# A two-layer hybrid trunk: the RWKV inversion in 32x32 products, and key products, key norms and the second scan in new places of the linear-attention state loop

**Profiler page.** The page is one execution under the profiler, slowest core; times in us unless marked ns, Lnnn a source line. Parts: engine busy times, 40 slices in busy tenths (PEclk is TensorE's granted clock), DMA queues, the critical chain, the costliest instruction groups (busy, mean ns, idle before and its releaser), DMA issues.

```text
span 2040.6 us, 37381 instructions
## 1 busy us (share of the span) xinstructions
PE 1923.5 (94%) x16214; PEld 1732.5 (85%) x16214; DVE 1038.2 (51%) x1623; ACT 712.0 (35%) x1192; POOL 34.4 (2%) x69
## 2 busy tenths in 40 slices
PE   6999999998889899999999999999988889999996
PEld 5899997986669769999989999989766787899996
DVE  2333335655566685333364333466446748633336
ACT  3222223445532343222252222245463324422221
POOL 0000000000000001000000000000000000000000
PEclk8999999999989999999999999999988799999998
DMA  7733336333661045333344333323244003433320
GB/s 323 294 123 125 127 129 238 113 115 124 247 279 70 26 165 182 129 124 123 124 165 145 123 123 123 127 81 124 104 166 178 3 4 122 170 124 123 123 103 31
DMA packets 41472, 277.71 MB, mean 136 GB/s; under 512 B 4778, under 2 KB 6810, under 8 KB 9344
## 3 DMA queue, kind: packets, MB, share of 16 engines
q1 hardware_dynamic: 35424, 255.34, 34.6%
q0 software_dynamic: 3312, 16.91, 2.1%
q10 hardware_dynamic: 2608, 3.56, 0.5%
HBM read 269.22 MB, written 3.41 MB: 134 GB/s over the span
## 4 chain that ended last, share of the span: by engine, by line
PE 82%; DVE 11%; ACT 3%; issue 2%; DMA 1%; ACTq 0%; SPq 0%; POOL 0%; DVEq 0%; POOLq 0%
PE bank L981 17%; PE bank L916 17%; PE bank L920 16%; PE bank L919 16%; PE bank L756 3%; PE bank L1369 1%; PE bank L1358 1%; PE bank L1376 1%; DVE ring_r L2158 1%; PE bank L765 1%; DVE ln_stat L2177 1%; DVE x L2175 1%; PE bank L837 1%; DVE arena L2168 1%; DMA ring<-weights 1%
## 5 line engine op out<-in xcount | busy, mean ns | idle before, releaser
L2158 DVE TENSOR_TENSOR ring_r<-ring,arena_r 128x1024 fp32r<-128x1024 f32 x328 | 387.8, 1222 | 703.7 <-ACT arena_r L1647 703.1
L916 PE MATMUL bank<-arena_r 128*128 128x384 f32 (+3 forms) x2056 | 698.7, 340 | 13.1 <-DVE arena_r L2207 10.8
L920 PE MATMUL bank<-arena_r,ring_r 128*128 128x384 f32 (+2 forms) x1816 | 603.3, 332 | 0.0
L919 PE MATMUL bank<-arena_r 128*128 128x384 f32 (+2 forms) x1816 | 601.5, 331 | 0.0
L916 PEld LDWEIGHTS bank<-arena_r 128*128 128x128 f32 x2056 | 389.9, 190 | 35.6 <-issue 19.4
L1647 ACT ACTIVATE arena_r<-ring 128x1024 fp32r<-128x1024 f32 x340 | 340.3, 1052 | 137.8 <-PE bank L920 136.6
L919 PEld LDWEIGHTS bank<-arena_r 128*128 128x128 f32 x1816 | 342.2, 188 | 3.5
L920 PEld LDWEIGHTS bank<-arena_r,ring_r 128*128 128x128 f32 x1816 | 342.2, 188 | 0.0
L981 PE MATMUL bank<-arena_r 128*128 128x512 f32 x1128 | 310.9, 393 | 0.3 <-issue 0.3
L1778 ACT ACTIVATE arena<-bank 128x384 f32<-128x384 f32 x88 | 43.3, 492 | 736.1 <-PE bank L920 736.1
L981 PEld LDWEIGHTS bank<-arena_r 128*128 128x128 f32 x1128 | 210.7, 188 | 42.2 <-issue 1.2
(11 more groups left out here) (293 smaller groups left out, 1834.9 us busy)
## 6 DMA issues: line engine op xcount, KB each, us to landing
ring<-weights SPq DMA_DIRECT2D x242, 1024.0 KB, 4.9
lnrow<-ln_in POOLq DMA_DIRECT2D x6, 1024.0 KB, 5.9
const<-consts POOLq DMA_DIRECT2D x1, 2211.0 KB, 9.5
arena<-gate POOLq DMA_DIRECT2D x4, 385.0 KB, 8.0
x<-x_in ACTq DMA_DIRECT2D x1, 1536.0 KB, 13.7
rows<-row_in POOLq DMA_DIRECT2D x2, 704.0 KB, 10.4
par<-par_in POOLq DMA_DIRECT2D x2, 662.5 KB, 7.6
y_out<-x SPq DMA_DIRECT2D x2, 512.0 KB, 2.6
```

What stands on the lines that cost most here:

```text
L916: mm = pe.matmul(out, w_h, h_h, start=start, stop=False, skip_group_check=True)
L919: pe.matmul(out, w_h, h_l, start=False, stop=False, skip_group_check=True)
L920: return pe.matmul(out, w_l, h_h, start=False, stop=stop, skip_group_check=True)
L2158: ve.tensor_tensor(low_unit((l, name), u) if out is None else out, raw, place.bitcast(F32), ALU.subtract).then_inc(w_ready, 1)
```

**Starting point.**

- time, median of 3 runs (lowest, highest): 2048.72 us (2044.47, 2058.74)
- profiled execution: its time, its span: 2042.87 us, 2040.6 us
- TensorE, VectorE, ScalarE busy over the span: 94%, 51%, 35%
- chain that ended last: TensorE, VectorE, ScalarE: 82%, 11%, 3%
- of that chain, the inversion's three product lines L1369, L1358, L1376: 1.4%, 1.3%, 1.1%
- TensorE busy, granted clock, 566 to 584 us (state loop, layer 0): 11.20 of 18 us, 0.90
- the same, 624 to 664 us (inversion, layer 0): 39.74 of 40 us, 1.00
- the same, 1578 to 1608 us (between the two, layer 1): 20.18 of 30 us, 0.56
- the same, 1608 to 1648 us (inversion, layer 1): 39.50 of 40 us, 1.00

**Reference program.**

```python
kk = heads(k * lp['rw_k_k'])
kk = kk / jnp.maximum(jnp.sqrt(jnp.sum(jnp.square(kk), -1, keepdims=True)), 1e-12)
...
def step(s, inp):
    r_t, w_t, k_t, v_t, kk_t, a_t = inp
    sa = jnp.einsum('bhvk,bhk->bhv', s, kk_t)
    s = (s * w_t[:, :, None, :] - sa[..., None] * (kk_t * a_t)[:, :, None, :]
         + v_t[..., None] * k_t[:, :, None, :])
    y = jnp.einsum('bhvk,bhk->bhv', s, r_t)
    return s, y
```

```python
s = (jnp.exp(b_last[:, :, 0, :])[..., None] * s
     + jnp.einsum('bhsd,bhse->bhde', kc * jnp.exp(b_last - b), vc))
```

**Change tried.** The inversion: at levels 1 to 4 each 64x64x64 product becomes two products of the 32x32 blocks on the diagonal, with only those 16 of the 32 columns that the mask keeps. At level 5 a product is one 32x32x32 product of the off-diagonal block.

The state loop: on TensorE the sum of the squared keys moves from the third step to ahead of the second, and the spread of the inverse norms from behind the loop to ahead of the third step. On ScalarE the root moves from the third step to the second. On VectorE the small key products, the squares, a copy of the end decays and the keys of direction 0 go ahead of the first state merge; state merges, gains and norms are interleaved anew; the sums of steps two and three go behind the scan. Two operands of the state merge move to memory of their own.

```diff
@@ TensorE, GLA state loop
-                            if i == 2:
+                            if i == 1:
                                 pe.wait_ge(squares, 1)
...
                                 mm.then_inc(norm_mm, 1)
+                            elif i == 2:
+                                pe.wait_ge(norm_inv, 1)
+                                for k in range(2):
+                                    for g in range(GROUPS):
+                                        o, width = pcol(g) - 1, P + 1 if g == 0 else P
+                                        for par in range(2):
+                                            n = 4 * g + 2 * k + par
+                                            mm = pe.matmul(ps[6 + k][64 * par:64 * par + 64, o:o + width],
+                                                           kk_norm[:, n:n + 1].to_broadcast([P, 64]), const[:, 0:width],
+                                                           start=True, stop=True)
+                                mm.then_inc(norm_wide, 1)
...
-                        pe.wait_ge(norm_inv, 1)
-                        for i in range(2):
...
-                        mm.then_inc(norm_wide, 1)
@@ TensorE, inversion
+                        def side(t, w, upper):
+                            return t.rearrange("p (n s w) -> p n s w", s=2, w=w)[:, :, upper, :]
+                        def level_products(v, g, bank, kind):
+                            w = 1 << v
+                            for d in range(2):
+                                for h, _, _, c in heads_chunks():
+                                    o = 64 * (4 * d + h)
+                                    x0, x1, low = xz[:, 0, g, d, h, :], xz[:, 1, g, d, h, :], am[:, g, d, h, :]
+                                    got, to = wsb[:, g, o:o + 64], ps[bank][:, o:o + 64]
+                                    if w == 32:
+                                        far = slice(64 * c + 32 * (1 - d), 64 * c + 32 * (1 - d) + 32)
+                                        near = slice(64 * c + 32 * d, 64 * c + 32 * d + 32)
+                                        rows, cols = slice(32 * d, 32 * d + 32), slice(32 * (1 - d), 32 * (1 - d) + 32)
+                                        if kind == "lx":
+                                            mm = pe.matmul(to[near, cols], low[far, rows], x0[far, cols], start=True, stop=True)
+                                        else:
+                                            mm = pe.matmul(to[near, cols], x1[near, rows], got[near, cols], start=True, stop=True)
+                                        continue
+                                    for e in range(2):
+                                        k, m = slice(64 * c + 32 * e, 64 * c + 32 * e + 32), slice(32 * e, 32 * e + 32)
+                                        if kind == "lx":
+                                            mm = pe.matmul(side(to[k, m], w, 1 - d), low[k, m], side(x0[k, m], w, 1 - d),
+                                                           start=True, stop=True)
+                                        elif kind == "xlx0":
+                                            mm = pe.matmul(side(to[k, m], w, 1 - d), x1[k, m], side(got[k, m], w, 1 - d),
+                                                           start=True, stop=True)
+                                        else:
+                                            mm = pe.matmul(side(to[k, m], w, d), got[k, m], side(x1[k, m], w, d),
+                                                           start=True, stop=True)
+                            return mm
...
-                                for d in range(2):
-                                    for h, _, _, c in heads_chunks():
-                                        k, o = slice(64 * c, 64 * c + 64), 64 * (4 * d + h)
-                                        mm = pe.matmul(ps[LX_BANK[g]][k, o:o + 64], am[k, g, d, h, :], xz[k, 0, g, d, h, :],
-                                                       start=True, stop=True)
-                                mm.then_inc(lx_mm, 1)
+                                level_products(v, g, LX_BANK[g], "lx").then_inc(lx_mm, 1)
...
+                                level_products(v, g, XLX_BANK[g], "xlx0").then_inc(xlx0_mm, 1)
...
+                                    level_products(v, g, LX_BANK[g], "xlx1").then_inc(xlx1_mm, 1)
@@ ScalarE, state loop
+                            if i == 1:
+                                sc.wait_ge(norm_sq, 1)
+                                sc.activation(kk_norm, kk_norm, ACT.Sqrt).then_inc(norm_root, 1)
...
-                            if i == GROUPS - 1:
-                                sc.wait_ge(norm_sq, 1)
-                                sc.activation(kk_norm, kk_norm, ACT.Sqrt).then_inc(norm_root, 1)
@@ VectorE, state loop
-                        state(0, 0)
-                        state(0, 1)
                         own.step(ve.tensor_scalar(ka1, prm("k_a"), -1.0, 1.0, ALU.mult, ALU.add))
...
                         ve.tensor_tensor(high[:, :, WIN], kk[:, :, WIN], kk[:, :, WIN], ALU.mult).then_inc(squares, 1)
-                        state(1, 0)
-                        state(1, 1)
+                        for d in range(2):
+                            end = P * ORDER[d][1] + (P - 1 if d == 0 else 0)
+                            own.step(ve.tensor_copy(gla_end_decay[:, d:d + 1], g_e0[:, d, end:end + 1]))
+                        own.settle()
+                        ve.wait_ge(gla_keysT, 2)
+                        keys(0)
+                        state(0, 0)
                         ve.wait_ge(att_std, 1)
                         own.link(ve.reciprocal(diff_ss, diff_ss))
                         gained(range(6))
-                        summed(0)
+                        state(0, 1)
                         ve.wait_ge(norm_mm, 1)
                         ve.tensor_scalar(kk_norm, ps[6][:, 0:12], 1e-24, None, ALU.max).then_inc(norm_sq, 1)
                         gained(range(6, GROUPS * HEADS))
-                        ve.wait_ge(gla_state, 4)
-                        keys(0)
-                        summed(1)
                         ve.wait_ge(norm_root, 1)
                         ve.reciprocal(kk_norm, kk_norm).then_inc(norm_inv, 1)
-                        summed(2)
-                        own.settle()
-                        ve.tensor_scalar(gla_ss, gla_ss, 1.0 / 64, NORM_EPS, ALU.mult, ALU.add).then_inc(gla_var, 1)
+                        summed(0)
+                        state(1, 0)
+                        state(1, 1)
                         ve.wait_ge(norm_wide, 1)
...
+                        summed(1)
+                        summed(2)
                         own.settle()
+                        ve.tensor_scalar(gla_ss, gla_ss, 1.0 / 64, NORM_EPS, ALU.mult, ALU.add).then_inc(gla_var, 1)
                         ve.tensor_tensor(sw[1][:, :, WIN], high[:, :, WIN], sw[1][:, :, WIN], ALU.subtract).then_inc(cum_ready, 1)
```

More of the change, by code:

```diff
@@ L423, in trunk_kernel @@
         g_klt = g_dist
+        g_got = wad[:, :, :].rearrange("p k n -> p (k n)").rearrange("p (d n) -> p d n", d=2)
         first_dist = wad[:, :, :].rearrange("p k n -> p (k n)")[:, P:P + TOK]
@@ L527, in trunk_kernel @@
         bonus = small[:, 136:160]
+        gla_end_decay = small[:, 160:162]
         first_bias = small[:, 192:216]
@@ L1365, in rwkv_units @@
                                     pe.wait_ge(xz_ready, g + 1)
[L1366 to L1371, removed]
-                                if v < RW_LEVELS - 1:
[L1373 to L1378, removed]
+                                level_products(v, g, XLX_BANK[g], "xlx0").then_inc(xlx0_mm, 1)
+                                if v < RW_LEVELS - 1:
+                                    level_products(v, g, LX_BANK[g], "xlx1").then_inc(xlx1_mm, 1)
                         def by_token(bank, src, g, done):
@@ L2532, in state @@
                             else:
-                                end = P * ORDER[d][i] + (P - 1 if d == 0 else 0)
-                                got = g_kl[:, d, 0:GLA_W]
+                                got = g_got[:, d, :]
                                 own.link(ve.tensor_tensor(got, ps[4 + d][:, 0:GLA_W], con("gla_blk"), ALU.mult))
-                                ve.scalar_tensor_tensor(g_st[:, d, 1, :], g_st[:, d, 1, :], g_e0[:, d, end:end + 1],
+                                ve.scalar_tensor_tensor(g_st[:, d, 1, :], g_st[:, d, 1, :], gla_end_decay[:, d:d + 1],
                                                         got, ALU.mult, ALU.add).then_inc(gla_state, 1)
```

**After the run.** Run time went up by 2.6%.

The changed kernel took 2103.39 us (median of 4 runs, 2091.21 to 2112.70) against 2051.14 us for the kernel before: a ratio of 1.0257, 95% interval 1.0205 to 1.0309. It is slower by some 52 us.

| stretch | before, us | after, us | difference |
|---|---|---|---|
| start to the transposed GLA keys, layer 0 | 565.7 | 567.7 | +2.0 |
| state loop and what follows, to the first product of the inversion, layer 0 | 58.6 | 53.0 | -5.5 |
| inversion, layer 0 | 39.9 | 68.3 | +28.4 |
| next 13 us of TensorE's work, layer 0 | 13.6 | 15.8 | +2.2 |
| from there to layer 1's transposed GLA keys | 882.7 | 887.0 | +4.3 |

The account below looks back on a forecast made before the run. The prediction took TensorE to set the inversion's pace and to wait for inverse norms in the state loop. Savings of 18 us and 10 us summed to 28 us, giving 2021 us, range 1997 to 2054.

Parts of the forecast that it names:

- 12 to 16 ns each: RWKV inversion: a small 32x32x32 product costs 12 to 16 ns against 29 ns, as read in the attention loop.
- -18 was forecast: RWKV inversion: at 12 ns a product, a level falls from 8.4 to 6.7 us; some 9 us per layer, 18 in all.
- The forecast's way to the other side: RWKV inversion: small products halve TensorE's clock, about 23 ns each, levels 13 us, kernel near 2072 us; slower given 0.11.
- The bound by VectorE: RWKV inversion: a level can't fall under VectorE's merges, 4.4 us, plus the wait at the turn of a level.
- Some 5 us sooner per layer, 10 in all: State loop: with key products and norms moved, what follows TensorE's 6.16 us wait starts 5 us sooner per layer, 10 in all.

**Why the prediction was wrong.**

The prediction was 2021 us, 28 us faster, with 1997 to 2054 as its range; the kernel got some 52 us slower. One term carries the miss.

- **The step that failed: "12 to 16 ns each" for a small product.** It was read off a burst of 48 products of 32x32x32 that the kernel before ran within 0.76 us, and its low end, 12 ns, was used for 2,496 of them. At its high end the forecast gain is already a loss: 64 products at 16 ns take 1.02 us, and the 32 that they replace took 0.93. In a burst the small products did start every 13 ns on the mean even at half clock (60 in 0.80 us), so the array could do what was forecast. But over the stage they came at 68.3 us / 2,496 = 27.4 ns: behind every 128 products with their weight loads, 256 instructions, TensorE stood idle for 0.8 to 2.5 us, waiting for the next instructions. A product of 64x64x64 had cost 29.2 ns. The change nearly doubled the instructions and so bought next to nothing per instruction: the inversion went from 40 to 68 us in each layer, +56.6 us where -18 was forecast.
- **The main cause is the number of TensorE's instructions in the inversion, which arrive no faster than 256 in some 3.5 us.** With the products put back to whole 64x64 blocks and the rest of the change kept, the kernel took 2038.88 us against 2050.01 for the kernel before, ratio 0.9938. With as many instructions as in the change but four times the columns in each, the inversion stayed at 71.2 us at a granted clock of 0.94; with half the instructions for the same columns, at a clock of 0.56, it took 38.9 us. Time followed the count in both, and neither the columns nor the clock.
- **What makes them late is in the trace.** Each of the 38 idle times of the two inversions ends 1.2 to 1.6 us after a packet of 16,384 bytes of the instruction queue has landed, one packet to 256 instructions; the small products used up such a block in 1.9 us, and the next came 3.3 to 4.0 us after the one before. The Trainium skill's section "Instruction fetch mechanics" of "Runtime: NRT & Kernel Launch" gives the block size, and calls the crossing mostly hidden; it is hidden at 29.2 ns a pair, where 128 pairs take 3.73 us, and not at 13 ns. Why a packet starts only 1.0 to 1.6 us after TensorE has set off on the block before it, no run shows.
- **The forecast's way to the other side, a clock at half and a kernel near 2072 us, came about in the clock but was not the cause.** The granted clock fell from 1.00 to 0.54 and 0.52 in the inversions, after the idle times had begun. The result on the slower side so looked like the named way and was another: with four times the columns and as many instructions the clock was 0.94 and the inversion still took 71.2 us. Idle time alone did not bring the clock down either, for it was nearly the same there, 29.6 us against 30.1; why it fell with the narrow products and hardly with the wide ones stays open. What the low clock can have cost lies behind the inversion, where TensorE's next 13.6 us took 15.8 and 15.0 us before the clock was back, some 3.6 us in all.
- **The bound by VectorE was never met.** Six merges of 0.73 us, 4.4 us a level, were read rightly but decided nothing: with TensorE at 27.4 ns a product the merges waited for TensorE, as before.
- **The state loop went as forecast.** "Some 5 us sooner per layer, 10 in all" measured 5.5 and 6.2 us, and TensorE's wait of 6.16 us for the inverse norms went down to 0.33 us. In layer 0 TensorE came to the first of the modulation products nearly 5 us sooner (582.71 against 587.58 us in the two timelines) and then waited for weights: the chain holds 10.16 us of a ring load there. Whether that wait took part of the gain, no run shows.

**What to carry to other kernels.**

Count the instructions before the columns: when a product is cut into smaller ones, ask for how long in a row TensorE will run them, and compare 128 weight-load-and-product pairs with the 3.5 us that 256 instructions took to come in this kernel. A pace read from a short burst holds for a burst; take the pace of a long stretch for a long stage. Idle time that the profile calls "issue" and that comes back every 256 instructions points to the instruction queue: lay its packets beside the idle times. A low granted clock beside idle time need not be its cause; a run that brings the clock back without changing the count tells.

**What the runs showed of the hardware that was not expected.**

- TensorE's instructions came at no more than 256 per some 3.5 us (13.7 ns each) over a long stretch, in packets of 16,384 bytes, each on its way for about 1 us and followed 1.2 to 1.6 us later by the end of an idle time of 0.8 to 2.5 us that the profile calls "issue". In layer 0's burst of 624.71 to 626.08 us, at a granted clock of 1.00 until 625.79 us, the 128 pairs took 1.37 us and the idle time behind them was the longer for it (2.46 us): 3.83 us together, where the bursts at 0.50 made it 3.46 to 3.74 us later in the stage.
- 64x64 blocks in two positions of the array cost 29.2 ns a pair with 64 columns as with 32, at full clock: half the columns saved nothing (39.52 against 39.55 us).
- Four 32x32 positions in turn started a pair every 13 ns on the mean at half clock (60 in 0.80 us); two positions every 26.6 ns (32 in 0.85 us). The Trainium skill, "TensorE: Matmul & The Clock Gate", section "Wait — 56ns, not 53.3ns?", says that starts never come closer than some 25 ns however small the product is. Within bursts the trace differs (13 ns); over the whole stage the mean, 27.4 ns, happens to lie near that figure.
